# Own and sample tokens alone in the last stages, as native fp32 products on column strips of 64 and 32

**Profile.** How to read it: one execution, slowest core, us unless ns; L and a number is a source line. 1 busy time by engine, 2 the same in 40 slices (tenths; PEclk the granted TensorE clock), 3 DMA queues, 4 the chain that set the end, 5 groups by cost and what they waited for, 6 DMA issues and landing times.

```text
span 378.5 us, 4723 instructions; the slowest of 8 cores (371.2 to 378.5 us)
## 1 busy us (share of the span) xinstructions
PE 363.8 (96%) x1748; PEld 285.1 (75%) x1748; DVE 294.8 (78%) x408; ACT 251.2 (66%) x298; POOL 28.3 (7%) x38
## 2 busy tenths in 40 slices
PE   7779999999969999999999999999999999999996
PEld 7669588588857557888888888888577888888884
DVE  2668999997686554999786969889679997969770
ACT  2644634164365567999978767687878999886630
POOL 6002700031410000000000000000000000000000
PEclk9989999999998999999999999999999999999999
DMA  7999982842697138999999999999999999999910
GB/s 212 279 344 328 318 143 57 302 160 83 218 297 236 36 130 259 314 334 347 345 342 345 352 342 343 316 344 339 347 336 339 320 339 347 345 343 348 347 76 28
DMA packets 16278, 103.91 MB, mean 275 GB/s; under 512 B 2240, under 2 KB 2504, under 8 KB 4736
## 3 DMA queue, kind: packets, MB, share of 16 engines
q1 hardware_dynamic: 14544, 98.65, 78.3%
q0 software_dynamic: 1552, 4.41, 4.3%
q10 hardware_dynamic: 160, 0.56, 0.5%
HBM read 102.34 MB, written 1.27 MB: 274 GB/s over the span
## 4 chain that ended last, share of the span: by engine, by line
PE 89%; DMA 4%; DVE 3%; ACT 2%; SPq 1%; issue 1%
PE ps L502 23%; PE ps L504 23%; PE ps L503 23%; DMA w_raw<-in_w 4%; PE ps L495 4%; PE ps L757 4%; PE ps L801 2%; PE ps L546 2%; PE ps L650 1%; PE ps L617 1%; DVE soft L1334 1%; PE ps L775 1%; SPq L398 1%; PE ps L590 1%; PE ps L719 1%
## 5 line engine op out<-in xcount | busy, mean ns | idle before, releaser
L1150 DVE TENSOR_TENSOR w_lo<-w_raw,w_hi 128x2048 fp32r<-128x2048 f32 x78 | 174.9, 2287 | 18.8 <-ACT w_hi L885 18.8
L885 ACT ACTIVATE w_hi<-w_raw 128x2048 fp32r<-128x2048 f32 x78 | 146.5, 1912 | 17.9 <-PE ps L504 11.4
L502 PE MATMUL ps<-w_hi,x_hi 128*128 128x512 f32 x160 | 64.8, 405 | 0.6 <-DVE x_lo L1427 0.6
L504 PE MATMUL ps<-w_hi,x_lo 128*128 128x512 f32 x160 | 63.4, 396 | 0.0
L503 PE MATMUL ps<-w_lo,x_hi 128*128 128x512 f32 x160 | 63.3, 395 | 0.0
L502 PE MATMUL ps<-w_hi,a_hi 128*128 128x512 f32 x128 | 51.1, 399 | 0.0
L504 PE MATMUL ps<-w_hi,a_lo 128*128 128x512 f32 x128 | 50.7, 396 | 0.0
L503 PE MATMUL ps<-w_lo,a_hi 128*128 128x512 f32 x128 | 50.6, 396 | 0.0
L502 PEld LDWEIGHTS ps<-w_hi,x_hi 128*128 128x128 f32 x160 | 30.1, 188 | 7.9 <-issue 1.4
L504 PEld LDWEIGHTS ps<-w_hi,x_lo 128*128 128x128 f32 x160 | 30.1, 188 | 7.2
L503 PEld LDWEIGHTS ps<-w_lo,x_hi 128*128 128x128 f32 x160 | 30.2, 189 | 6.5
(11 more groups left out here) (227 smaller groups left out, 445.0 us busy)
## 6 DMA issues: line engine op xcount, KB each, us to landing
w_raw<-in_w SPq DMA_DIRECT2D x89, 1024.0 KB, 9.6
xT<-in_x SPq DMA_DIRECT2D x4, 512.0 KB, 8.1
cst<-in_cst SPq DMA_DIRECT2D x1, 1376.5 KB, 25.9
w_raw<-in_w SPq DMA_DIRECT2D x2, 512.0 KB, 9.3
ws<-in_ws POOLq DMA_DIRECT2D x1, 512.0 KB, 9.2
sgu_g<-in_sgu_g POOLq DMA_DIRECT2D x1, 512.0 KB, 9.9
sgu_b<-in_sgu_b POOLq DMA_DIRECT2D x1, 512.0 KB, 11.5
x<-in_xt ACTq DMA_DIRECT2D x1, 512.0 KB, 3.3
```

Source lines behind the costliest of these rows:

```text
L502: pe.matmul(out, hi, to_hi, start=first, stop=False)
L504: return pe.matmul(out, lo, to_hi, start=False, stop=last)
L885: act.activation(w_hi[hi_slot[m]][:, :, :], w_raw[slot[n // 2]][:, :, :], ACT.Copy).then_inc(hi_done, 2)
L1150: dve.tensor_tensor(w_lo[slot[n // 2]][:, :, :], w_raw[slot[n // 2]][:, :, :], w_hi[hi_slot[m]][:, :, :].bitcast(F32), ALU.subtract).then_ ...
```

**Timings so far.**

| What | Value |
|---|---|
| Time, median of 3 runs | 378.01 us |
| The profiled execution's own time | 380.31 us |
| Span of the profiled core (5, the slowest) | 378.5 us |
| Spans of all cores | 371.2 to 378.5 us |
| PE busy | 363.8 us, 96% |
| DVE busy | 294.8 us, 78% |
| ACT busy | 251.2 us, 66% |
| DMA over the span | 103.91 MB, mean 275 GB/s |
| Chain that ended last | PE 89%, DMA 4%, DVE 3%, ACT 2% |

**Task.**

```python
def chunk_spatial_gate(h, w_in, ln_g, ln_b, w_s, b_s, w_out):
    n, length, _ = h.shape
    lc = min(length, CHUNK)
    z = jax.nn.gelu(h @ w_in)
    u, v = jnp.split(z, 2, axis=-1)
    v = layer_norm(v, ln_g, ln_b)
    ...
    mix = jnp.einsum('hij,ncjhd->ncihd', w, vc) + jnp.swapaxes(b_s[:, :lc], 0, 1)[:, :, None]
    g = u * mix.reshape(n, length, D_C)
    return g @ w_out, v

def sq_relu_mlp(h, w_up, w_down):
    a = jax.nn.relu(h @ w_up)
    return (a * a) @ w_down

def reference(...):
    ...
    for layer in range(DEPTH):
        hp = rms_norm(xp, norm_mix_g[layer])
        hs = rms_norm(xs, norm_mix_g[layer])
        ...
            mix_p, _ = chunk_spatial_gate(hp, w_in_c[o], sgu_ln_g[o], sgu_ln_b[o],
                                          w_spatial[o], b_spatial[o], w_out_c[o])
            xp = xp + mix_p
        ...
        xp = xp + sq_relu_mlp(rms_norm(xp, norm_ffn_g[layer]), w_ff_up[layer], w_ff_down[layer])
        xs = xs + sq_relu_mlp(rms_norm(xs, norm_ffn_g[layer]), w_ff_up[layer], w_ff_down[layer])
```

**Change tried.** Behind the gating mix (output projection of the gating layer and MLP of layer 1) only the 64 own tokens and the 8 sample tokens (padded to 32 columns, SW = 32) are carried. Each weight pair is used raw, with no split on ScalarE and VectorE. For each feature tile of 128 rows the own tokens (128x64 stationary) multiply the left half of the weight columns into partitions 0 to 63 and the right half into partitions 64 to 127; the sample tokens (128x32 stationary) multiply four quarters of the weight columns into four strips of 32 partitions. Within a pair all own products come first, then all sample products. The residual is packed into that layout (`x_p`) by ten small GpSimd transfers ahead of the stage, the sums of squares are folded over the strips with a small product, and the up projection is done in 4 parts of 1024 columns instead of 8 of 512. Three transposes turn a packed half back to features, instead of four for a group of 512. The weights of the last MLP lie in another order, at the same size; the output `y` lies packed and the host puts its rows back.

```diff
 OWN = S // CORES
+SW = 32
+OC = OWN + SW
+QG = 256
+XW = QG + P
...
-NATIVE = (range(B_Q, B_V), range(B_OUT, B_OUT + GB), range(B_SO, B_SO + GB))
+NATIVE = (range(B_Q, B_V), range(B_OUT, B_OUT + GB), range(B_SO, BLOCKS))
+UPS = 4
...
+            pool.wait_ge(w_used, used(B_SV - 1))
+            pool.memset(x_p[:, :, QG:XW], 0.0).then_inc(pad_done, 1)
+            pool.memset(g_f[:, :, OWN:OC], 0.0).then_inc(pad_done, 1)
+            pool.dma_start(fold[:, :, :], i["fold"]).then_inc(fold_in, 16)
+            pool.wait_ge(x_new, 2 * DG)
+            pool.wait_ge(pad_done, 2)
+            def residual(dst, src, at, width):
+                pool.dma_start(dst, src.rearrange("p (g c) -> p g c", g=DG)[:, :, at:at + width]).then_inc(packed_in, 16)
+            for t in range(2):
+                residual(x_p[OWN * t:OWN * t + OWN, :, 0:QG], x1[OWN:P, :], QG * t, QG)
+            for j in range(P // SW):
+                for r in range(REQ):
+                    at = SW * j + NQ * r
+                    residual(x_p[at:at + NQ, :, QG:XW], x1[GAP * r:GAP * r + NQ, :], P * j, P)
...
+            def own_products(ks, x, last, own, smp, len_own, w_own, w_smp):
+                def of_own():
+                    for kk, k in enumerate(ks):
+                        for t in range(2):
+                            pe.matmul(ps[OWN * t:OWN * t + OWN, own, 0:len_own], x[:, k, 0:OWN], w_own(kk, t), start=(k == 0),
+                                      stop=(k == last), skip_group_check=True)
+                def of_samples():
+                    for kk, k in enumerate(ks):
+                        for n in range(P // SW):
+                            mm = pe.matmul(ps[SW * n:SW * n + SW, smp, 0:len_own // 2], x[:, k, OWN:OC], w_smp(kk, n),
+                                           start=(k == 0), stop=(k == last), skip_group_check=True)
+                    return mm
+                of_own()
+                return of_samples()
+            def own_group(b, ks, x, g):
+                pe.wait_ge(*raw_in(b))
+                def w_own(kk, t):
+                    return raw(b)[:, G * kk + QG * t:G * kk + QG * t + QG]
+                def w_smp(kk, n):
+                    return raw(b)[:, G * kk + P * n:G * kk + P * n + P]
+                own_products(ks, x, KT - 1, BANK_OWN[g], BANK_SMP[g], QG, w_own, w_smp).then_inc(w_used, 1)
+            def own_pair(b, k, x, last, own, smp):
+                pe.wait_ge(*raw_in(b))
+                def w_own(kk, t):
+                    return raw(b + kk)[:, G * t:G * t + G]
+                def w_smp(kk, n):
+                    at = G * (n // 2) + P * (n % 2)
+                    return raw(b + kk)[:, G * (n // 2):G * (n // 2) + G].rearrange("p (g c) -> p g c", g=DG)[:, :, at % QG:at % QG + P]
+                own_products((k, k + 1), x, last, own, smp, G, w_own, w_smp).then_inc(w_used, 2)
+            def turn_packed(src, g, bank, at):
+                for i in range(QG // P):
+                    out = ps[:, bank, :][:, 0:4 * OC].rearrange("p (t i c) -> p i t c", t=2, i=2)[:, i, :, 0:OWN]
+                    pe.transpose(out, src(g, P * i), ident)
+                out = ps[:, bank, :][:, 0:4 * OC].rearrange("p (j c) -> p j c", j=4)[:, :, OWN:OC]
+                return pe.transpose(out, src(g, at), ident)
+            def turn_xp(g):
+                pe.wait_ge(xp_new, g + 1)
+                turn_packed(lambda g, c: x_p[:, g, c:c + P], g, BANK_X[g], QG).then_inc(xp_turned, 1)
+            def fold_sums():
+                pe.wait_ge(xp_sq, 2 * DG)
+                pe.wait_ge(fold_in, 16)
+                for part in range(2):
+                    for g in range(DG):
+                        mm = pe.matmul(ps[:, 7, part:part + 1], fold[:, part, :], sums[:, DG * part + g:DG * part + g + 1],
+                                       start=(g == 0), stop=(g == DG - 1), skip_group_check=True)
+                mm.then_inc(xp_folded, 1)
...
-            native(B_SO, BANK_SO, lambda k: pe.wait_ge(gh_done, 1), lambda n: turn_gated(1) if n == 1 else None)
-            second_half(B_SO, BANK_SO, 2, 3)
-            mlp(1, B_UP1, B_DOWN1, 4)
+            for n, (g, block_of_group) in enumerate(FROM_X):
+                if n == 0:
+                    pe.wait_ge(gf_done, 2)
+                elif n == GB:
+                    pe.wait_ge(gf_done, 4)
+                if block_of_group == 0 and g == 1:
+                    pe.wait_ge(u_gelu, DG)
+                own_group(B_SO + n, range(KB * block_of_group, KB * block_of_group + KB), g_f, g)
+                if n == 1:
+                    turn_gated(1)
+                elif n == FIRST_DONE:
+                    turn_xp(0)
+            def turn_ap(part):
+                pe.wait_ge(ap_done, part + 1)
+                if part >= 1:
+                    pe.wait_ge(af_done, DG * part)
+                for g in range(DG):
+                    mm = turn_packed(lambda g, c: a_p[:, c:c + P] if c >= G else a_p[:, QG * g + c:QG * g + c + P], g,
+                                     BANK_A[g], G + P * g)
+                mm.then_inc(ap_turned, 1)
+            for part in range(UPS):
+                if part >= 2:
+                    pe.wait_ge(rp_done, 2 * (part - 1))
+                for k in range(0, KT, 2):
+                    if part == 0:
+                        pe.wait_ge(xf_done, k + 2)
+                    own_pair(B_UP1 + KT * part + k, k, x_f, KT - 1, BANK_OWN[part % 2], BANK_SMP[part % 2])
+                    if part == 0 and k == 0:
+                        turn_xp(1)
+                    elif part == 0 and k == 4:
+                        fold_sums()
+                    elif part >= 1 and k == 2:
+                        turn_ap(part - 1)
+            for k in range(0, FT, 2):
+                pe.wait_ge(af_done, DG * (k // KT) + (k % KT) // 4 + 1)
+                own_pair(B_DOWN1 + k, k, a_f, FT - 1, BANK_Y[0], BANK_Y[1])
+                if k == 2:
+                    turn_ap(UPS - 1)
...
+            def gated_out(j):
 
                 act.wait_ge(g_turned, j + 1)
-                act.activation(dst[:, 4 * j:4 * j + 4, :], ps[:, BANK_G[j], :].rearrange("p (t q) -> p t q", t=4), ACT.Copy)\
-                   .then_inc(gh_done, 1)
-
-            hi_upto(B_SO + GB + 2)
-            gated_out(merged, 0)
-            hi_upto(B_SO + GB + 4)
+                act.wait_ge(pad_done, 2)
+                turned = ps[:, BANK_G[j], :].rearrange("p (t q) -> p t q", t=4)
+                ks = slice(4 * j, 4 * j + 4)
+                act.activation(g_f[:, ks, 0:OWN], turned[:, :, OWN:P], ACT.Copy).then_inc(gf_done, 1)
+                for r in range(REQ):
+                    it = act.activation(g_f[:, ks, OWN + NQ * r:OWN + NQ * r + NQ], turned[:, :, GAP * r:GAP * r + NQ], ACT.Copy)
+                it.then_inc(gf_done, 1)
...
+            for g in range(DG):
+                act.wait_ge(xp_new, g + 1)
+                for part, cols in enumerate((slice(0, QG), slice(QG, XW))):
+                    act.activation(junk[:, XW * g + cols.start:XW * g + cols.stop], x_p[:, g, cols], ACT.Square,
+                                   accum_out=sums[:, DG * part + g:DG * part + g + 1]).then_inc(xp_sq, 1)
+            act.wait_ge(xp_folded, 1)
+            rsqrt(r_p[:, :], ps[:, 7, 0:2], 1.0 / D, eps[:, 0:1], xp_r)
+            act.wait_ge(xp_r, 1)
+            for part in range(UPS):
+                act.wait_ge(w_used, used(B_UP1 + KT * (part + 1) - 1))
+                act.activation(relu_p[:, 0:G], ps[:, BANK_OWN[part % 2], :], ACT.Relu, scale=r_p[:, 0:1]).then_inc(rp_done, 1)
+                act.activation(relu_p[:, G:DG * XW], ps[:, BANK_SMP[part % 2], 0:QG], ACT.Relu, scale=r_p[:, 1:2])\
+                   .then_inc(rp_done, 1)
+                act.wait_ge(rp_done, 2 * part + 2)
+                if part >= 1:
+                    act.wait_ge(ap_turned, part)
+                act.activation(a_p[:, :], relu_p[:, :], ACT.Square).then_inc(ap_done, 1)
+            act.wait_ge(y_new, 1)
+            for g in range(DG):
+                act.dma_start(o["y"][:, XW * g + QG:XW * g + XW], x_p[:, g, QG:XW]).then_inc(stored, 16)
...
-            dve.wait_ge(gh_done, DG)
-            for k in range(CT, KT):
-                dve.tensor_tensor(t_lo[:, k, :], ps[:, BANK_G[1], P * (k % 4):P * (k % 4) + P], t_hi[:, k, :].bitcast(F32),
-                                  ALU.subtract).then_inc(tl_done, 1)
-            norm_x(2, B_SO, BANK_SO, GB, x1)
-            mlp(1, B_UP1)
-            norm_x(3, B_DOWN1, BANK_DOWN, 4 * GB, y)
+            dve.wait_ge(packed_in, 16 * (2 + REQ * P // SW))
+            for g in range(DG):
+                dve.wait_ge(w_used, used(B_SO + (2 * GB if g else FIRST_DONE) - 1))
+                dve.tensor_tensor(x_p[:, g, 0:QG], ps[:, BANK_OWN[g], 0:QG], x_p[:, g, 0:QG], ALU.add)
+                dve.tensor_tensor(x_p[:, g, QG:XW], ps[:, BANK_SMP[g], 0:P], x_p[:, g, QG:XW], ALU.add).then_inc(xp_new, 1)
+                dve.wait_ge(xp_turned, g + 1)
```

(145 more changed lines are left out.)

**Predicted.** TensorE was taken to pace the changed stretch, the weight stream close behind: 266.96 + 94 (MLP) + 15 (output projection) + 5 (turns, fold) = 381, plus 3.2 and half a microsecond gives 384.7; predicted 384 us, range 374 to 395.

**Effect.** New time over old: 1.0075, so slower.

The changed kernel takes 380.52 us (median of 10 runs, 379.23 to 381.76) where the kernel before takes 377.94 us. The ratio is 1.0075, with a 95% interval of 1.0054 to 1.0095: it is slower by 2.0 to 3.6 us. (One of the ten runs of the kernel before took 424.65 us, in a slower state of the chip, and the ratio leaves it out.) The forecast was 384 us, 6 us slower, with a range of 374 to 395. The measured time lies in the range and the direction was right, but the forecast difference is more than double the measured one.

A forecast was written before the change was run, and what follows sets the result against it.

The forecast's parts named there:

- TensorE sets the pace, the split is off the path: Stretch behind the mix: PE busy 80.83 of 81.6 us, so taking the split away gives nothing by itself.
- Two strips run two records at once, and four strips four: Strip products of a pair: own 1.78 us on two strips, samples 0.89 if all four run at once, which no row shows.
- The MLP's pairs: 32 pairs of the MLP on TensorE: about 2.93 us each, 94 us in all.
- A native record: One record of 512 columns on the full array: (3.60 - 0.59) / 7 = 0.44 us.
- the gap at a width change: Between own and sample products: each change of strip width costs 0.06 to 0.1 us, twice a pair.
- an allowance for four strips that start one behind the other: In an MLP pair: four strips start staggered, counted without a size of its own in the 2.93 us.
- The output projection: Gating output projection with half-length records: estimated at 15 us.
- Turns and fold: Turns of gated and packed halves and the fold, on TensorE: add 5 us.
- The end: Behind the last matmul: the old 3.2 us plus half a microsecond for a third add.
- The weights never limit it: Weight stream, about 3.05 us a pair at 341 GB/s: all in by 361.6 us, never the limit.
- If four strips run only two at a time, 415 us: Bad side, sample products on four strips: 0.9 us a pair more gives 415 us.
- without a gap, 372 us: Strongest other way: no width gap, four strips full, 2.67 us a pair, end at 372 us; chance of faster 0.2.

**Why the kernel is 2.6 us slower, and why 6 was forecast.**

**The main cause.** The bound of the last 108 us was TensorE's own work, and the change makes its products 9.5 us shorter but puts 11.6 us of pauses between them. Own tokens are multiplied on strips of 64 and sample tokens on strips of 32, and TensorE pauses for 0.145 us each time that it changes from one to the other. The products of a pair of weight blocks (1 MB, 36 pairs in all) take 2.58 us. Each of the 32 pairs of the MLP brings two changes of width, and so does each of the 8 single blocks of the output projection, 80 in all. Worked out from steps in the traces:

| On TensorE, behind the mix | before | after |
|---|---|---|
| products | 68 blocks split (6 records of 0.234 us) and 16 native records of 0.43 us: 102.4 us | 36 pairs of 2.58 us: 92.9 us |
| changes of strip width | none | 80 of 0.145 us: 11.6 us |
| turns, the fold, waits (the remainder) | 6.0 us, 0.8 of it waits | 5.8 us, no waits |
| stretch | 108.4 us | 110.3 us |

The remainder after holds eight more changes of width, between strips and the full array at the turns and the fold, about 1.2 us by the same 0.145.

The step of the split products is that of the 24 records between two turns of the kernel before, on core 2, less the turn's own 0.43 us: (6.05 - 0.43) / 24 = 0.234 us.

```profile
303.99 0.60 PE L801 MATMUL ps<-cst,a_tok 128*128 128x128 f32 x4
310.04 0.60 PE L801 MATMUL ps<-cst,a_tok 128*128 128x128 f32 x4
```

The 9.5 us that the strips save are more than eaten by 11.6 us of width changes. The stretch is 1.95 us longer, and the end, with three adds of PSUM behind the last product in place of one, is 0.4 us longer: 2.4 us of the measured 2.6. The proof is the kernel that does the same products with two pairs in each phase (a phase is a row of products of one width). It changes width 48 times and not 80, its stretch is 3.5 us shorter, and it took 377.11 us, 0.1 to 0.5% under the kernel before, where the changed kernel took 380.52.

With the width, the PSUM bank and the record length change too. In the trace of the kernel before these two cost nothing where the width stays. On the full array, 8 native records of 512 columns are followed by 4 turn records of 128 columns into another bank, and then by 8 records of 512 again (core 2):

```profile
259.70 3.60 PE L757 MATMUL ps<-w_raw,merged 128*128 128x512 f32 x8
263.14 0.60 PE L845 MATMUL ps<-cst,gated 128*128 128x128 f32 x4
263.57 3.60 PE L757 MATMUL ps<-w_raw,merged 128*128 128x512 f32 x8
```

The steps are 3.44 us, which is 8 times 0.43, and 0.43 us, which is 4 times a quarter of it. There is no pause between them.

**"TensorE sets the pace, the split is off the path": right, nearly.** With the split left out of the kernel before, and TensorE's work left in, the time fell by 0.3% (0.03 to 0.6%) and TensorE's stretch by 0.5 us of 108.34. That half microsecond is one wait of TensorE for an add of VectorE, which goes away. In the 81.6 us before the last weights are in, VectorE went from 71.81 to 7.41 us of work and ScalarE from 68.62 to 16.93 (core 5 before and core 2 without the split; columns: stretch, its length, busy time of PE, PEld, DVE, ACT, POOL, clock, DMA share, GB/s):

```profile
280.00:361.60 81.60, 81.60 (x369) 65.96 (x368) 7.41 (x14) 16.93 (x32) 0.00 (x0) 1.00 0.95 325
```

With the sample products left out of the changed kernel the time fell by 10.8 us, which a kernel paced by the weight stream would not do.

**Two strips run two records at once, and four strips four: right.** Native full-width products in the whole stretch took 398.0 us, at 3.43 us a pair. Own products on two strips cost half of that, 1.72 us, and sample products on four strips a quarter, 0.86 us; with a change of 0.145 us before each phase these make 1.865 and 1.005, and the trace has 1.87 and 1.00. So four strips really run four at a time, also with records half as long: the 16 records of 128 columns of the output projection took 0.58 us, again 0.43 plus 0.145. The Trainium skill, TensorEngine Tiling (Array Packing), section Theoretical Speedup, gives up to 4x for a dimension of 32 or less, and the trace agrees, with 0.25 of the full-width time.

**The step that failed: the sizes of the terms.** The mechanism held, but the forecast put TensorE's stretch at 114 us (94 for the MLP, 15 for the output projection, 5 for turns) and it took 110.3.

- The MLP's pairs were put at 2.93 us and took 2.87: 91.8 us instead of 94. A native record was written down as 0.44 us, but the timeline it was read from gives (3.60 - 0.59) / 7 = 0.43; that made the products 2.67 instead of 2.58 us. As the gap at a width change had been read as what remains over the products, it came out as 0.06 to 0.1 us instead of the 0.12 that the same timeline holds (1.84 us for four steps of 0.43), and was 0.145 here. On top stood an allowance for four strips that start one behind the other, and no run shows it: changes into four strips cost what changes into two do. The errors have opposite signs and cancel in part, which is luck, and 2.2 us were left.
- The output projection was put at 15 us and took 12.7 (8 blocks of 1.59). The 15 was an estimate without a sum or a row. The own products of a block take 1.01 us and the sample products 0.58, with records of 128 columns one behind the other every 0.43 / 16 = 0.027 us.
- Turns and fold were put at 5 us; what is not product or change of width takes 5.8.
- The end was put at half a microsecond more, and took 0.4.

Together this is 3.7 us too much on a difference of 2.4. The forecast difference was the small rest of two sums of 108 and 114 us, so an error of 3% in one of them more than doubled it.

**"The weights never limit it": right here, but barely.** TensorE waited for weights nowhere in the changed stretch, and had 13.5 us to do when the last were in. But the stream runs at 337 to 341 GB/s, one pair in about 3.1 us, and TensorE's 110.3 us for 36 pairs are 3.06 us a pair with turns: it keeps up because it is ahead. When sample products were left out, over 30 us of TensorE's time went and only 11 came back, as TensorE then waited 21.6 us for weights. The changed form could win about 11 us before it meets the stream.

**"If four strips run only two at a time, 415 us" and "without a gap, 372 us":** neither came. Four strips do run at once, and the gap is there, 0.145 us each time. The pause is the same in both directions and for records of 128, 256 and 512 columns. The Trainium skill, TensorEngine Tiling (Array Packing), section Key Properties, says that a change of tiling mode drains the engine. The pause of 0.145 us agrees with that; the drain itself no row shows.

**What to carry to other kernels.**

Before a busy engine is relieved, ask whether it is the one that paces the stretch: with the split left out, two engines lost 116 us of work in a stretch of 82 us, and TensorE's stretch became only 0.5 us shorter. Column strips paid in full here for few stationary columns, but each change of strip width had a fixed price, so gather many products of one width before changing: two pairs a phase turned 0.75% slower into 0.3% faster. And when a forecast is the difference of two long sums, divide the rows again and do not guess a term for which a row is missing. Here 3% of one sum was the whole error.

**What the runs showed of the hardware that was not expected.**

- Strips of 32 of the stationary side ran four at a time at the full rate, with records of 128 columns following one another every 0.027 us, and no lag for the start of one strip behind the other that the sums can show.
- A change between strips of 64 and 32 cost 0.145 us each time, whatever the length of the records around it; two rows with strips of 32 in the trace of the kernel before, at 0.43 us a record of 512 columns, had shown 0.11 and 0.12 us. Why they are shorter is open.
- VectorE and ScalarE passing over the weights beside TensorE did not slow its products: 24 of them and a turn took 6.05 us with the split and 6.06 us without it.
